# Gate times up kept in its PSUM bank, and a new order at the first and last pairs of a feed-forward block

## The diff under test

The product of gate and up is made on VectorE in the PSUM bank of the pair (`ups`), rounded by ScalarE into its high half (`z_high`) and subtracted by VectorE into its low half (`rest`), for every pair; GpSimd does neither any more. TensorE's first product of a pair waits for the low half of the pair two before. In the `ple` loop the sigmoids go into two PSUM banks instead of four SBUF tiles. ScalarE's work for pair 0 and for the high halves around it is put in another order (`first_ahead`), with another wait before the first copies; the down tiles' weights use four buffers up to the last four loads instead of the last eight.

```diff
-PLACE = [q % 4 if q < LOADS - 8 else q % 2 for q in range(LOADS)]
+PLACE = [q % 4 if q < LOADS - 4 else q % 2 for q in range(LOADS)]
-        GATE, UP, PROD = ([yr[:, 2 * n + e, :] for e in range(2)] for n in range(3))
+        SIGMOID = (3, 1)
+        GATE, UP = ([yr[:, 2 * n + e, :] for e in range(2)] for n in range(2))
...
                 for i in range(NT):                                  # SyncE, down weights
-                    if g == 2 and i >= 2:
+                    if i < 4:
+                        release_pair(STARTS[g] + n - 2 + i // 2, i % 2)
+                    elif g == 2 and i >= 6:
                         release_out(g, i - 2)
-                    elif i < 4:
-                        release_pair(STARTS[g] + n - 2 + i // 2, i % 2)
                     else:
                         release_out(g, i - 4)
...
-            def gated(p):                                            # GpSimd
-                pool.wait_ge(f_added, added(p, 2))
-                pool.wait_ge(f_kept, kept(p, 4))
-                pool.tensor_tensor(PROD[p % 2], UP[p % 2], SGB[:, p % 2, :], O.mult).then_inc(f_prod, 1)
-            def rounded(p):
-                pool.wait_ge(f_zhi, made_before(p) + 1)
-                pool.tensor_tensor(Z[DEPTH][1][:, p % 8, :], PROD[p % 2], Z[DEPTH][0][:, p % 8, :].bitcast(f32),
-                                   O.subtract)\
-                    .then_inc(z_ready, 1)
...
                 if p >= 2:                                           # TensorE, before A11
-                    pe.wait_ge(f_added, added(p - 2, 2))
+                    pe.wait_ge(z_ready, DEPTH * 40 + 24 + p - 1 + PRIMED)
...
-                act.wait_ge(sg_used, max(k - 2 - 3, 0) + PRIMED)     # ScalarE, ple loop
-                read(k, SGB[:, k % 4, :], A.Sigmoid, bias=col(B_PLE, k - 2))
+                act.wait_ge(sg_used, max(k - 2 - 1, 0) + PRIMED)
+                read(k, xp[:, SIGMOID[k % 2], :], A.Sigmoid, bias=col(B_PLE, k - 2))
-            high_pair(0, S2)                                         # ScalarE, behind the loop
-            high_pair(0, S4)
-            act.wait_ge(sg_used, 8 + PRIMED)
-            diff_high(2)
-            high_pair(0, S3)
             act.preload_act_table(A.Silu)
-            high_pair(1, A11)
+            def z_high(p):
+                act.wait_ge(f_prod, p + 1)
+                act.activation(Z[DEPTH][0][:, p % 8, :], xp[:, p % 2, :], A.Copy).then_inc(f_zhi, 1)
+            def first_ahead(m):
+                if m == A12:
+                    high_pair(0, S2)
+                    high_pair(0, S4)
+                if m == S1:
+                    act.wait_ge(sg_used, 8 + PRIMED)
+                    diff_high(2)
+                    high_pair(0, S3)
+                if m == A22:
+                    high_pair(1, A11)
+                    high_pair(1, A12)
+                if m > A22:
+                    ahead(0, FF_GROUPS[0], 9 + 2 * (m - S2))
+                    ahead(0, FF_GROUPS[0], 10 + 2 * (m - S2))
...
                             if p == 0:                               # before the copy GATE <- b
-                                act.wait_ge(f_sum, summed(0, S4))
+                                act.wait_ge(sg_used, 1 + PRIMED)
...
-                        ahead(g, n, 7 * (p - STARTS[g]) + m + 8)
+                        if p == 0:
+                            first_ahead(m)
+                        else:
+                            ahead(g, n, 7 * (p - STARTS[g]) + m + 8)
                         if m == A22 and p > STARTS[g]:
-                            act.wait_ge(f_prod, made_before(p - 1) + 1)
-                            act.activation(Z[DEPTH][0][:, (p - 1) % 8, :], PROD[(p - 1) % 2], A.Copy).then_inc(f_zhi, 1)
+                            z_high(p - 1)
+                last = STARTS[g] + n - 1
+                z_high(last)
...
-                tt(TT[:, k % 2, :], SGB[:, k % 4, :], PL[:, i, :], O.mult).then_inc(sg_used, 1)   # VectorE, ple loop
+                sg = xp[:, SIGMOID[k % 2], :]
+                tt(sg, sg, PL[:, i, :], O.mult)
                 dve.drain()
-                stt(cv[:, i, 0:T], yr[:, i, :], ALPHA, TT[:, k % 2, :], O.mult, O.add)
+                stt(cv[:, i, 0:T], yr[:, i, :], ALPHA, sg, O.mult, O.add).then_inc(sg_used, 1)
...
             def ups(p):                                              # VectorE
                 e = p % 2
+                a = xp[:, e, :]
                 dve.wait_ge(f_free, unit(p, S3) + 1)
-                tt(UP[e][:, first], xp[:, e, first], UP[e][:, first], O.add)
-                tt(UP[e][:, second], xp[:, e, first], KEPT5[e], O.add).then_inc(f_added, 1)
+                tt(a[:, second], a[:, first], KEPT5[e], O.add)
+                dve.drain()
+                tt(a[:, first], a[:, first], UP[e][:, first], O.add).then_inc(f_added, 1)
+                dve.drain()
+                dve.wait_ge(f_kept, kept(p, 4))
+                tt(a, a, SGB[:, e, :], O.mult).then_inc(f_prod, 1)
+            def rest(p):
+                r = p % 8
+                dve.wait_ge(f_zhi, p + 1)
+                tt(zlo[:, r, :], xp[:, p % 2, :], zhi[:, r, :].bitcast(f32), O.subtract).then_inc(z_ready, 1)
...
                         low(p + 1, S2, S4)
+                    if p > STARTS[g]:
+                        rest(p - 1)
                     gate(p)
...
                 ups(last)
-                dve.drain()
-                dve.wait_ge(f_kept, kept(last, 4))
-                tt(TT[:, 1, :], UP[last % 2], SGB[:, last % 2, :], O.mult)
-                dve.drain()
-                dve.wait_ge(z_ready, DEPTH * 40 + 24 + last + PRIMED)
-                split(zhi[:, last % 8, :], zlo[:, last % 8, :], TT[:, 1, :], z_ready)
+                rest(last)
                 dve.drain()
+                    if g == 2 and i == 0:                            # before the first down sum
+                        dve.wait_ge(f_lo, pool_out(g, 3, 1))
```

More of the change, by code:

```diff
@@ L103, in is_last @@
     return p % 8 == 7 or p == PAIRS - 1
-def made_before(p):
-    return p - p // 8
 def added(p, n):
@@ L522, in low_half @@
                 pool.tensor_tensor(half_slot(wlo, j), src, half_slot(whi, j).bitcast(f32), O.subtract).then_inc(f_lo, 1)
-            def gated(p):
-                pool.wait_ge(f_added, added(p, 2))
-                pool.wait_ge(f_kept, kept(p, 4))
-                pool.tensor_tensor(PROD[p % 2], UP[p % 2], SGB[:, p % 2, :], O.mult).then_inc(f_prod, 1)
-            def rounded(p):
-                pool.wait_ge(f_zhi, made_before(p) + 1)
-                pool.tensor_tensor(Z[DEPTH][1][:, p % 8, :], PROD[p % 2], Z[DEPTH][0][:, p % 8, :].bitcast(f32),
-                                   O.subtract)\
-                    .then_inc(z_ready, 1)
             for g, n in enumerate(FF_GROUPS):
-                first, last = STARTS[g], STARTS[g] + n - 1
-                for p in range(first, last + 1):
+                for p in range(STARTS[g], STARTS[g] + n):
                     low_half(unit(p, A11), source(p, A11))
-                    if p >= first + 2:
-                        gated(p - 2)
                     low_half(unit(p, A12), source(p, A12))
                     low_half(unit(p, A22), source(p, A22))
-                    if p >= first + 2:
-                        rounded(p - 2)
                 for i in range(NT):
@@ L549, in _ @@
                         low_half(unit_out(g, i, h), raw_out(g, i, h))
[L550 to L553, removed]
             pool.wait_ge(ds_ready, 1)
@@ L1202, in down @@
                 if i == 0:
-                    pe.wait_ge(f_added, added(STARTS[g] + n - 2, 2))
+                    pe.wait_ge(z_ready, DEPTH * 40 + 24 + STARTS[g] + n - 1 + PRIMED)
                 for h in range(2):
@@ L1946, in _ @@
                                 act.wait_ge(f_added, added(p - 2, 2))
+                            else:
+                                act.wait_ge(sg_used, 7 + PRIMED)
                             act.activation(KEPT5[e], c, A.Copy).then_inc(f_kept, 1)
```

## What the kernel has to compute

```python
hid = jax.nn.silu(jnp.einsum("bsd,df->bsf", h1, w_ffn_gate[i])) * jnp.einsum("bsd,df->bsf", h1, w_ffn_up[i])
ffn = jnp.einsum("bsf,fd->bsd", hid, w_ffn_down[i])                      # D = 1024, D_FF = 2816
ple = (jax.nn.sigmoid(jnp.einsum("bsd,de->bse", h1, w_ple_gate[i]) + b_ple_gate[i])
       * jnp.einsum("bsr,rd->bsd", p[i], w_ple[i]))
h = _layer_norm(ALPHA * h1 + ffn + ple, ln2_g[i], ln2_b[i])
```

## The kernel as it stood

| | |
|---|---|
| time, median of 3 runs (lowest, highest) | 2982.14 us (2980.64, 2982.42) |
| the profiled execution: its own time, its span | 2981.22 us, 2979.4 us |
| busy share of the span: TensorE, VectorE, ScalarE, GpSimd | 99%, 64%, 43%, 48% |
| 2600 to 2650 us (pair 0 to 3): TensorE busy, VectorE busy, granted clock | 44.65 us, 43.23 us, 0.93 |
| 2650 to 2700 us (pairs of the first group): the same | 49.98 us, 35.13 us, 1.00 |
| 2900 to 2950 us (last pairs, first down tiles of the last group): the same | 45.08 us, 28.85 us, 1.00 |
| one matmul of 256 columns to the next at full clock (2605.19, 2605.30, 2605.42, ...) | 0.12 us |
| a VectorE operation with an operand in PSUM, 128x512; 128x256 | 0.69 us; 0.41 us |
| a VectorE sum of two SBUF tiles, 128x512, in a steady pair (L2853, L2855) | 1.77 us, 1.79 us |

### One profiled run, no edit

One profiled execution on the slowest core, in us unless ns is written; L12 is line 12 of the kernel. 1 busy time (PEld: TensorE's weight loads), 2 busy tenths in 40 slices (PEclk: granted clock), 3 DMA queues, 4 the chain that ended last, 5 costly groups with the idle time before them and its releaser, 6 DMA issues.

```text
span 2979.4 us, 43731 instructions
## 1 busy us (share of the span) xinstructions
PE 2945.5 (99%) x15008; PEld 2457.6 (82%) x15008; DVE 1913.7 (64%) x2855; ACT 1282.9 (43%) x2065; POOL 1444.1 (48%) x1056
## 2 busy tenths in 40 slices
PE   8999999999999999999999999999999999999997
PEld 6888888878888888888887888888888888798996
DVE  7985577874524598568688544377773343884756
ACT  4243333484333424333347533246553323553544
POOL 5443443455555443443355545544343544565754
PEclk9999999999999999999999999999999999999999
DMA  4322322213333332222231233332222323223322
GB/s 152 99 72 77 92 80 83 85 43 100 92 99 102 123 96 85 85 84 77 79 92 51 86 99 94 96 113 75 75 78 92 107 85 119 92 100 100 116 89 81
DMA packets 73870, 271.34 MB, mean 91 GB/s; under 512 B 8192, under 2 KB 9088, under 8 KB 73088
## 3 DMA queue, kind: packets, MB, share of 16 engines
q1 hardware_dynamic: 70560, 254.84, 27.7%
q10 hardware_dynamic: 3168, 14.61, 1.3%
HBM read 264.17 MB, written 5.24 MB: 90 GB/s over the span
## 4 chain that ended last, share of the span: by engine, by line
PE 83%; issue 7%; POOL 6%; DVE 2%; ACT 1%; DVEq 1%; DMA 0%; POOLq 0%; ACTq 0%
PE gem L578 15%; PE gem L580 15%; PE gem L579 14%; POOL wlo L475 5%; PE xp L1153 2%; PE xp L1155 2%; PE xp L1154 2%; PE gem L1013 2%; PE gem L1015 2%; PE gem L1014 2%; PE gem L705 2%; PE gem L703 2%; PE gem L704 2%; PE gem L823 2%; PE gem L825 1%
## 5 line engine op out<-in xcount | busy, mean ns | idle before, releaser
L475 POOL TENSOR_TENSOR wlo<-raw,whi 128x512 fp32r<-128x512 f32 x820 | 1136.7, 1409 | 1356.4 <-ACT whi L1238 1356.4
L1238 ACT ACTIVATE whi<-raw 128x1024 fp32r<-128x1024 f32 x410 | 432.3, 1056 | 498.1 <-PE gem L580 329.3
L578 PE MATMUL gem<-zhi,whi 128*128 128x512 f32 x1312 | 512.1, 390 | 0.3 <-DVE zlo L1992 0.3
L580 PE MATMUL gem<-zhi,wlo 128*128 128x512 f32 x1312 | 510.7, 389 | 0.0
L579 PE MATMUL gem<-zlo,whi 128*128 128x512 f32 x1312 | 510.5, 389 | 0.0
L578 PE MATMUL gem<-hhi,whi 128*128 128x512 f32 x1104 | 430.3, 390 | 0.0
L580 PE MATMUL gem<-hhi,wlo 128*128 128x512 f32 x1104 | 429.6, 389 | 0.0
L579 PE MATMUL gem<-hlo,whi 128*128 128x512 f32 x1104 | 429.5, 389 | 0.0
L578 PEld LDWEIGHTS gem<-zhi,whi 128*128 128x128 f32 x1312 | 246.3, 188 | 51.6 <-DVE zlo L1992 0.8
L580 PEld LDWEIGHTS gem<-zhi,wlo 128*128 128x128 f32 x1312 | 246.2, 188 | 51.7
L579 PEld LDWEIGHTS gem<-zlo,whi 128*128 128x128 f32 x1312 | 246.3, 188 | 50.9
(11 more groups left out here) (506 smaller groups left out, 6030.6 us busy)
## 6 DMA issues: line engine op xcount, KB each, us to landing
raw<-in_slabs SPq DMA_DIRECT2D x448, 512.0 KB, 3.5
U<-in_slabs SPq DMA_DIRECT2D x30, 512.0 KB, 3.6
U<-in_x SPq DMA_DIRECT2D x4, 512.0 KB, 6.5
U<-in_x ACTq DMA_DIRECT2D x1, 2048.0 KB, 9.9
xsave<-U ACTq DMA_DIRECT2D x1, 2048.0 KB, 6.6
U<-xsave ACTq DMA_DIRECT2D x1, 2048.0 KB, 8.7
out_y<-yr SPq DMA_DIRECT2D x8, 256.0 KB, 2.2
tab<-in_tab_ret ACTq DMA_DIRECT2D x2, 512.0 KB, 4.7
```

The source lines that it names most:

```text
L475: part = pool.tensor_tensor(wlo[:, k % 4, c], raw[:, k % 2, c], whi[:, k % 4, c].bitcast(f32), O.subtract)
L578: pe.matmul(o, wh, hi, start=(n == 0), stop=False)
L580: mm = pe.matmul(o, wl, hi, start=False, stop=(n == len(terms) - 1))
L1238: act.activation(whi[:, k % 4, :], raw[:, k % 2, :], A.Copy).then_inc(hi_done, 1)
```

## Measured

The edit hardly moved the run time (+0.15%).

The changed kernel takes 2986.4 us (median of 20 runs, 2986.04 to 2987.71) beside 2982.29 us before: a ratio of 1.0015, 95% interval 1.0009 to 1.0021; the medians lie 4.1 us apart. The profiled execution took 2987.51 us with a span of 2985.7 us, 6.3 us more than the span of before. Twelve of the 20 executions took 2986.0 to 2986.5 us and eight, the profiled one among them, 2987.3 to 2987.7.

What follows compares the result with a forecast made beforehand. TensorE was taken to bound the kernel nearly everywhere, but VectorE to set the pace of the steady pairs. Against 2982.29 us before, +9 us there and -5 us at the end gave 2986 us, range 2972 to 2997.

Steps and rivals of the forecast that it cites:

- the main term: Steady pairs: VectorE sets the pace; about 1.5 us a pair added, 0.9 back, net 0.6 in some 15 pairs, +9 us.
- What VectorE gets back from GpSimd: Steady pairs: of two SBUF sums slowed by GpSimd, the second comes free, the first stays slow; 0.9 us back a pair.
- I count nothing: Pair 0: TensorE's 5.2 us wait for the gate's copy only moves to VectorE's add, at most 1 us earlier; no gain counted.
- About 5 us: End of the feed-forward part: waits before the last pair's last product and the last down product go, about 5 us saved.
- The wait behind the late load: Last pair, before its last product: up to 2.8 us for a ScalarE copy queued behind a late weight load; should go.
- the one for VectorE's split: Before the last down product: TensorE's 2.1 us wait should go, with three short PSUM steps and a ScalarE rounding.

## Review

### Why the prediction was right

The time, 2986.4 us, is the predicted 2986, and the mechanism of the main term is the one that was forecast: VectorE's round, 0.56 us longer in each steady pair. Two smaller terms, at pair 0 and at the end, were off and partly cancelled.

**VectorE's round is the main cause: as predicted.** The forecast was that VectorE sets the pace of the steady pairs, since it repeats every 10.34 us where TensorE's matmuls need 10.05, and that the change lengthens its round by 0.6 us a pair, +9 us. Measured: 10.90 instead of 10.34 us a pair, +0.56, and in sum about 8.4 us over the three groups of pairs (3.24, 2.77 and 2.34, without what the new order alone did there). The forecast took VectorE as busy from one pair to the next; in the traces it idles 1.3 us of each steady round, both times for ScalarE and never for TensorE. That its round sets the pace was shown by moving one operation: with the subtraction of the low half on VectorE put where VectorE idles, the pair fell to 10.34 us and the kernel to 2977.9 us; with the same operations in a busy place, and the PSUM bank also given back early, the pair stayed at 10.94 and the kernel took 2987.5 us. So it is neither the new wait for the bank nor the amount of work alone, but work in a round that has no room except 1.3 us in which it waits for ScalarE.

**What VectorE gets back from GpSimd: right in size, the other one of the two sums.** The forecast was that one of two sums of SBUF tiles would no longer collide with GpSimd, 0.9 us. Added were 0.98 us (product and drains) and 0.59 us (subtraction), given back 0.98 us by the first sum (from its start to that of the second), whose length fell from 1.77 to 0.78 us; the second stayed at 1.79. I had expected the first to stay slow and the second to be freed. The traces show whole operations taking turns: a GpSimd operation that began just ahead of VectorE's first sum kept that sum until its end; in the changed kernel the first sum meets the change from one GpSimd operation to the next and goes through, and GpSimd's second operation is stretched from 1.29 to 1.74 us and then holds the second sum. The Trainium skill says so of this pair of engines ("SBUF — State Buffer", section "SBUF: two separate sides"): of a VectorE instruction with two SBUF inputs and a GpSimd instruction that reads SBUF, the one that starts first has the shared ports for its whole instruction and the other waits. The trace agrees: about 0.78 or 1.79 us, nothing between in the steady pairs.

**"I count nothing" for pair 0: wrong by 2.7 us.** The part that was argued held: the wait moved on by one product, to VectorE's add of the gate's first half behind two sums of the next pair, with the same 5.4 us, and the stretch at half clock behind it (granted clock 0.50, 1.2 GHz) moved along. The add came 1.6 us earlier after the start of pair 0 (11.1 us instead of 12.7), where at most 1 us had been forecast, mostly since the first of the two sums took 0.70 us instead of 1.78. What the step missed lies one operation later. In the new order ScalarE makes the high half of pair 1's first weight sum only behind a copy that waits for pair 0's fifth product, and VectorE stands idle for 3.9 us; TensorE pays in pair 1, which took 13.83 us instead of 10.12. With the new order, the sigmoids in PSUM and the buffers alone, and the product left on GpSimd, the first eight pairs took 92.27 us against 89.53; with the product on VectorE alone 92.68; with both 95.51: 2.74 and 3.15 add up to the 5.98 of the change within 0.1. I had followed the chain up to the stall and had not asked what the engines that wait there are needed for next.

**"About 5 us" at the end: 6.0 us.** The wait behind the late load (3.0 us) and the one for VectorE's split (2.4 us) went as forecast; the second stood before the last product of the last group's first down tile, not before the last down product as the forecast had it. The same wait in the first two groups, 0.3 us each, was not counted. With the product on VectorE alone, and the buffers as before, the wait behind the late load already shrank from 2.8 to 0.4 us, so the longer use of four buffers had little left to save.

The sum in the traces, from pair 0 on: 8.4 + 2.7 - 6.0 = +5.1 us, against +9 - 5 = +4 forecast and 4.1 us between the medians. That the time was met so closely is partly luck: the misses, +2.7 at pair 0, -1.0 at the ends and -0.6 in the steady pairs, add up to +1.1 us.

### What to carry to other kernels

An engine that is not full can still set the pace (VectorE was busy for 70% of the time from 2650 to 2700 us before and 77% after): look whether its round, idle gaps included, ever waits for the engine that looks full. Here VectorE's two gaps a pair were its own round trips through ScalarE, so that added work cost its full length, unless it was put into a gap; the place of one 0.6 us operation was worth 0.6 us in each steady pair, 8.5 us in all against the changed kernel. When a wait is removed by a new order, follow the order past that wait: what was put behind it may be what the next stage needs first.

### What the runs showed of the hardware that was not expected

Short stalls of TensorE hardly show in the list of waits: in the changed kernel's steady pairs 0.84 us a pair were lost by the distances between matmuls, 0.20 of them in the list, and in the kernel before 0.26 us a pair with no entry at all. The busy share of the page, 99%, hides them too.

The half clock behind the same stall lasted unequally: about 4 us in the kernel before, from 2614.85 to 2618.99 us of the span; 3.4 us in the changed one, from 2617.54 to 2620.89; 6 us with the new order alone and the product on GpSimd, from 2616.29 to 2622.2; and 5.9 and 3.2 us in the two kernels that moved VectorE's subtraction of the low half into a busy and into an idle place, by the distance of 0.21 instead of 0.12 us between matmuls. Between 14 and 28 matmuls were 0.09 us slower each, so kernels with the same stall differ by up to about 1.2 us for that alone; why it lasts unequally stays open.
